# A fused decoder step: the front end in another order, norm sums as matmuls, and half-array matmuls in pairs

### What does this kernel compute?

```python
h = rms_norm(x, g_mix)
z = h @ w_in               # columns: u | v | q | k | v | gate_A | gate_B
u  = gelu(u);  vg = layer_norm(gelu(v))
y_A = u * (tril(w_s) @ vg + b_s)                        # per 128-position chunk, 8 groups of 64
q, k = rotary(q), rotary(k)
y_B = sink_softmax(q @ k.T * HEAD_DIM ** -0.5, band) @ v   # 8 heads of 64, 2 K/V heads, window 128
x = x + (sigmoid(ga) * (y_A @ w_pa) + sigmoid(gb) * (y_B @ w_pb)) @ w_o
x = x + conv_ffn(rms_norm(x, g_ffn))                    # 1024 -> 2 x 3072 -> 1024
y = rms_norm(x, g_final)
```

### What does the change do?

The weight chunks come as Q, gating values, K/V, U, gates. K/V becomes a split chunk, and three gates (3, 5, 7) are whole in place of K/V, the second U chunk and gate 0. The sums of squares of the first norm go straight from the squares to eight matmuls with a matrix of ones; before, VectorE reduced them first. K and V are made from normalised inputs, and ScalarE takes over the gain of the previous block. The gating values are transposed and normalised before the scores. The scores of the two K/V heads alternate between the upper and the lower 64 rows of the array; P.V and the mixing write 64-column halves of it in turn. The splits are spread over other places in the lists of ScalarE and VectorE.

```diff
-C_Q, C_KV, C_GV, C_U, C_GB, C_GA = 0, 2, 3, 5, 7, 11
+C_Q, C_GV, C_KV, C_U, C_GB, C_GA = 0, 2, 4, 5, 7, 11
...
-WHOLE = tuple(range(C_U)) + (C_U + 1, C_GB, C_O) + tuple(C_UP + j for j in UP_WHOLE)
+GATE_WHOLE = (3, 5, 7)
+WHOLE = tuple(range(C_KV)) + tuple(C_GB + i for i in GATE_WHOLE) + (C_O,) + tuple(C_UP + j for j in UP_WHOLE)
...
-GATE_HI_SPLITS, GATE_LO_SPLITS = (2, 2, 0, 2, 3, 1, 0, 0, 2), (2, 0, 3, 1, 1, 2, 2)
+GATE_HI_SPLITS = (1, 1, 1, 1, 1, 1, 1, 2)
+SOFTMAX_LO_SPLITS, GATE_LO_SPLITS = (1, 1, 0), (0, 1, 1, 1, 1, 1, 1)
...
+        sp.dma_start(Xp[:, :, :], x_prev).then_inc(x_in[2], 16)
         load_w(1)
...
-        sp.dma_start(Xp[:, :, :], x_prev).then_inc(x_in[2], 16)
         sp.dma_start(ropesb[:, :, :], rope).then_inc(rope_in, 16)
+        load_w(3)
+        load_w(4)
...
-        load_w(3)
+        load_w(5)
+        sp.dma_start(lnvb[:, :, :], lnv).then_inc(lnv_in, 16)
...
+        for k in range(KT):
+            last = A(H0[:, k, T:TK], Xp[:, k, :], ACT.Copy, scale=colsb[:, 0, k:k + 1])
+        last.then_inc(gp_rdy, 1)
         norm_root(2, slice(T, TK))
+        split_h(1)
...
+        act.wait_ge(hp_rdy, 1)
+        A(Hph[:, :, :], H0[:, :, T:TK], ACT.Copy, scale=X_UP).then_inc(hp_hi, 1)
+        split_hi(2)
+
+        act.wait_ge(w_used, C_GV + 2)
+        A(gvT[:, :, :], PH[:, 4:6, :, 0:T].rearrange("p b h c -> p (b h) c"), ACT.Gelu_apprx_tanh).then_inc(gv_rdy, 1)
+        split_hi()
         act.wait_ge(w_used, C_KV + 1)
...
+        A(Vt[:, :], PS[:, 3, 0:TK], ACT.Copy, scale=back(C_KV)).then_inc(v_ev, 1)
         split_hi()
...
+        gate(0)
+        softmax(1)
         act.wait_ge(nmE_done, 1)
...
-        V.tensor_reduce(ssum[:, 0:T], sq1[:, :, 0:T].rearrange("p k t -> p t k"), AX.X, ALU.add).then_inc(ss_done, 1)
+        for i in range(2):
+            t = slice(4 * i, 4 * i + 4)
+            dve.wait_ge(x_in[i], 16)
+            TT(H0[:, t, 0:T], X[:, t, :], colsb[:, 0, t].unsqueeze(2).broadcast_to([P, 4, T]), ALU.mult)\
+                .then_inc(h0_rdy, 1)
         norm_mean(1, slice(0, T), 7)
         norm_rstd(1, slice(0, T))
...
-        dve.wait_ge(sq_done, 3)
-        V.tensor_reduce(ssum[:, T:TK], sq1[:, :, T:TK].rearrange("p k t -> p t k"), AX.X, ALU.add).then_inc(ss_done, 1)
         norm_mean(2, slice(T, TK), 6)
         norm_rstd(2, slice(T, TK))
...
+        dve.wait_ge(gp_rdy, 1)
+        TT(H0[:, :, T:TK], H0[:, :, T:TK], rstd[:, T:TK].unsqueeze(1).broadcast_to([P, KT, P]), ALU.mult)\
+            .then_inc(hp_rdy, 1)
+        split_h(1)
...
+        dve.wait_ge(hp_rdy, 1)
+        dve.wait_ge(hp_hi, 1)
+        STT(Hpl[:, :, :], H0[:, :, T:TK], X_UP, Hph[:, :, :], ALU.mult, ALU.subtract).then_inc(hps_rdy, 1)
...
+        split_lo(2)
+        dve.wait_ge(k_swap, 1)
+        STT(K[:, 0:TK], PS[:, 2, 0:TK], back(C_KV), ropesb[:, 0, :], ALU.mult, ALU.mult).then_inc(k_cos, 1)
+        link(STT(Ksw[:, :], Ksw[:, :], back(C_KV), ropesb[:, 1, :], ALU.mult, ALU.mult))
+        dve.wait_ge(k_cos, 1)
+        TT(K[:, 0:TK], K[:, 0:TK], Ksw[:, :], ALU.add).then_inc(k_rdy, 1)
...
+
+        dve.wait_ge(gvt_done, 1)
+        for i, (n, bank) in enumerate(((P, 0), (EX, 5))):
+            link(V.bn_stats(bst[0:n, i, :], PS[0:n, bank, :]))
+            link(V.bn_aggr(mv[0:n, i, :], bst[0:n, i, :]))
...
+        dve.wait_ge(lnv_done, 1)
+        link(newton(lnr[:, 0, :], lnr[:, 1, :], lnr[:, 2, :], lnr[:, 2, :], lns_done, 1))
+        dve.wait_ge(lnv_in, 16)
...
+            TT(v[:, :], v[:, :], lnvb[0:n, 1, :], ALU.add).then_inc(vn_rdy, 1)

...
         TS(Pe[:, :], Pe[:, :], stE[:, 5:6], None, ALU.mult).then_inc(pnE_done, 1)
-
-        dve.wait_ge(gvt_done, 1)
-        for i, (n, bank) in enumerate(((P, 0), (EX, 5))):
...
-        last.then_inc(ya_mix, 1)
-        dve.wait_ge(ya_mix, 1)
-        dve.wait_ge(u_rdy, 2)
-        TT(YA[:, :, :], YA[:, :, :], U[:, :, :], ALU.mult).then_inc(ya_rdy, 1)
-
-
         dve.wait_ge(conv_in, 32)
...
+        def squares(n, ks, bank, c):
+            for k in ks:
+                last = MM(PS[:, bank, c], ones[:, :], sq1[:, k, c], start=k == 0, stop=k == KT - 1)
...
+        pe.wait_ge(sq_done, 1)
+        squares(1, range(0, 4), 7, slice(0, T))
+        pe.wait_ge(sq_done, 2)
+        squares(1, range(4, KT), 7, slice(0, T))
...
-        pe.wait_ge(ss_done, 1)
-        MM(PS[:, 7, 0:T], ones[:, :], ssum[:, 0:T], start=True, stop=True).then_inc(stat_done, 1)
+        pe.wait_ge(sq_done, 3)
+        squares(2, range(KT), 6, slice(T, TK))
         pair(C_Q + 1, 1, gained)
-        wait_w(C_KV)
...
+        wait_w(C_KV)
+        pe.wait_ge(hs_rdy, 1)
+        for h in range(2):
+            for k in range(KT):
+                parts(C_KV, h * KT + k, PS[:, 2 + h, 0:T], Hh[:, k, :], Hl[:, k, :], k == 0, k == KT - 1)
+        pe.wait_ge(hps_rdy, 1)
+        for h in range(2):
...
+        pe.wait_ge(v_done, 2)
+        pair(C_U, 6, own, Hh, Hl)
...
+        pe.wait_ge(gv_rdy, 1)
...
+        last.then_inc(gvt_done, 1)
+
+        pair(C_U + 1, 7, own, Hh, Hl)
...
+        pe.wait_ge(k_rdy, 1)
         pe.wait_ge(v_ev, 1)
-        pe.wait_ge(q_rdy, 1)
-        TR(PS[:, 0, blk(0)], Vt[:, 0:P], ident[:, :])
-        TR(PS[:, 0, blk(1)], Vt[:, T:TK], ident[:, :])
...
-        for g in range(KVH):
-            if g == 1:
-                pe.wait_ge(gv_rdy, 1)
-            for r in range(GRP):
+        for r in range(GRP):
+            for g in range(KVH):
                 last = MM(PH[:, 1 + 2 * g + r // 2, r % 2, :], Q[rows_of[g], r, 0:P],
                           K[rows_of[g], :].rearrange("p (a c) -> p a c", a=2)[:, :, 0:P], start=True, stop=True)
-            last.then_inc(s_done, 1)
-
...
+        last.then_inc(s_done, 1)
...
         gate(0)
+        pe.wait_ge(vn_rdy, 2)
+        TR(PS[:, 0, blk(0)], Vt[:, 0:P], ident[:, :])
+        TR(PS[:, 0, blk(1)], Vt[:, T:TK], ident[:, :])
+        TR(PS[0:EX, 0, blk(2)], Vt[:, P:T], ident[:, :]).then_inc(vt_done, 1)
+        pe.wait_ge(qz_rdy, 1)
+        pe.wait_ge(kc_rdy, 1)
+        qz = Qz[:, :, :].rearrange("p e h -> p (e h)")
+        MM(PS[0:ER, 5, 0:T], qz, K[:, 0:T], start=True, stop=True)
+        MM(PS[0:ER, 5, T:T + P], qz, Kc[:, 0:P], start=True, stop=True).then_inc(se_done, 1)
+        gate(1)
         probs(0)
-        gate(1)
+        gate(2)
         probs(1)
-        gate(2)
-
-        for g in range(KVH):
-            pe.wait_ge(pt_rdy, g + 1)
-            if g == 0:
-                pe.wait_ge(vn_rdy, 1)
-            for kt in range(2):
-                last = MM(PS[:, g, :], V2[:, kt, :], PT[:, g, kt, :], start=kt == 0, stop=kt == 1)
-            last.then_inc(pv_done, 1)
         gate(3)
+
+        pe.wait_ge(pt_rdy, 2)
+        pe.wait_ge(v_rdy, 1)
+        for kt in range(2):
+            for g in range(KVH):
+                last = MM(PS[rows_of[g], g, :], V2[:, kt, HD * g:HD * g + HD], PT[:, g, kt, :],
+                          start=kt == 0, stop=kt == 1)
+        last.then_inc(pv_done, 2)
+
+        pe.wait_ge(tri_done, 1)
+        for a in range(4):
+            for e in range(2):
+                MM(PS[rows_of[e], 3, blk(a)], vn[:, HD * (2 * a + e):HD * (2 * a + e) + HD], ws[:, 2 * a + e, :],
+                   start=True, stop=True)
+        for a in range(4):
+            for e in range(2):
+                last = MM(PS[rows_of[e], 4, EX * a:EX * a + EX], vnE[:, HD * (2 * a + e):HD * (2 * a + e) + HD],
+                          wsE[:, 2 * a + e, :], start=True, stop=True)
+        last.then_inc(mix_done, 1)
...
-        pe.wait_ge(ya_mix, 1)
+        pe.wait_ge(ys_rdy, 2)
         branch(C_PB, 0, YB, YBh, YBl)
-        pe.wait_ge(ys_rdy, 2)
```

More of the change, by code:

```diff
@@ L89, in build @@
     ident, ones, warm = sb("ident", [P, P]), sb("ones", [P, P]), sb("warm", [P, 1])
-    ropesb = sb("ropesb", [P, 2, TK])
+    ropesb, ropeq = sb("ropesb", [P, 2, TK]), sb("ropeq", [P, 2, T])
     K, Ksw = sb("K", [P, 2 * T]), sb("Ksw", [P, TK])
@@ L127, in build @@
                           for i, n in enumerate(("YBh", "YBl", "YAh", "YAl")))
+    Hph, Hpl = (at(n, [P, KT, P], R_S + 64 + i * size(KT // 2, P), F16) for i, n in enumerate(("Hph", "Hpl")))
+    assert 64 + 2 * size(KT // 2, P) <= 4 * size(2, T)
     R_A = R_S + 4 * size(2, T)
@@ L172, in build @@
         sem("h0_rdy"), sem("rstd_rdy"), sem("h_rdy"), sem("h_hi"), sem("hs_rdy"))
+    gp_rdy, hp_rdy, hp_hi, hps_rdy, rq_rdy = (
+        sem("gp_rdy"), sem("hp_rdy"), sem("hp_hi"), sem("hps_rdy"), sem("rq_rdy"))
     q_cos, q_swap, q_rdy, k_cos, k_swap, k_rdy, v_ev, vt_done, v_rdy = (
@@ L261, in _ @@
         sp.dma_start(Vc[:, :], v_cache).then_inc(cache_in, 16)
-        load_w(4)
-        sp.dma_start(lnvb[:, :, :], lnv).then_inc(lnv_in, 16)
-        load_w(5)
+        load_w(6)
         sp.dma_start(ws[:, :, :], ws_t).then_inc(ws_in, 16)
@@ L267, in _ @@
         sp.dma_start(bs[:, :, :], bs_t).then_inc(bs_in, 16)
-        load_w(6)
+        for c in range(7, 9):
+            load_w(c)
         sp.dma_start(cpar[:, :, :, :], conv_par).then_inc(conv_in, 16)
```

(209 more changed lines are left out.)

15 lines of the change are left out of this document (1 added, 14 removed).

### Where does the old version spend its time?

One profiled execution on the slowest core, in us unless ns is written; L12 is line 12 of the kernel. 1 busy time (PEld: TensorE's weight loads), 2 busy tenths in 40 slices (PEclk: granted clock), 3 DMA queues, 4 the chain that ended last, 5 costly groups with the idle time before them and its releaser, 6 DMA issues.

```text
span 228.5 us, 6275 instructions; the slowest of 8 cores (225.5 to 228.5 us)
## 1 busy us (share of the span) xinstructions
PE 212.5 (93%) x2670; PEld 203.9 (89%) x2670; DVE 188.3 (82%) x359; ACT 155.7 (68%) x249; POOL 26.6 (12%) x53
## 2 busy tenths in 40 slices
PE   8579996999999999999999999999999999999950
PEld 7479994799878999999999999999999998999950
DVE  2437868949979899795989999999988899899573
ACT  3301737899679649505459899899987995888430
POOL 0000001000000000000001250615544121000000
PEclk9999997699999999999999999999999999999996
DMA  5999999999999999959999999999999999993002
GB/s 162 219 345 309 337 329 307 353 328 347 336 340 316 349 278 323 326 194 301 316 333 344 318 317 334 327 321 351 326 344 336 336 338 338 323 340 132 3 0 94
DMA packets 12350, 66.65 MB, mean 292 GB/s; under 512 B 1800, under 2 KB 3617, under 8 KB 4898
## 3 DMA queue, kind: packets, MB, share of 16 engines
q1 hardware_dynamic: 12178, 66.23, 88.1%
q10 hardware_dynamic: 144, 0.01, 0.1%
HBM read 65.03 MB, written 1.21 MB: 290 GB/s over the span
## 4 chain that ended last, share of the span: by engine, by line
PE 67%; DMA 12%; DVE 9%; SPq 6%; ACT 3%; issue 2%; DVEq 0%; ACTq 0%
PE PS L787 17%; PE PS L792 15%; PE PS L794 14%; PE PS L793 14%; DMA W<-in_w_all 12%; DVE Wl L494 4%; DVE cc L731 2%; PE PS L856 2%; PE PS L899 2%; SPq L241 1%; SPq L261 1%; PE PS L915 1%; ACT Wh L310 1%; PE PS L885 1%; SPq L253 1%
## 5 line engine op out<-in xcount | busy, mean ns | idle before, releaser
L494 DVE SCALAR_TENSOR_TENSOR Wl<-W,Wh 128x2048 f16<-128x2048 f32 x40 | 91.6, 2299 | 6.5 <-ACT Wh L310 6.4
L310 ACT ACTIVATE Wh<-W 128x2048 f16<-128x2048 f32 x40 | 75.2, 1900 | 7.4 <-DMA W<-in_w_all 7.3
L787 PE MATMUL PS<-H,W 128*128 128x131 f32 (+1 forms) x608 | 72.1, 276 | 3.6 <-DMA W<-in_w_all 3.6
L787 PEld LDWEIGHTS PS<-H,W 128*128 128x128 f32 x608 | 69.8, 189 | 4.5 <-DMA W<-in_w_all 4.3
L792 PE MATMUL PS<-Hh,Wh 128*128 128x131 f16 x336 | 60.6, 224 | 0.1
L793 PE MATMUL PS<-Hl,Wh 128*128 128x131 f16 x336 | 60.6, 222 | 0.0
L794 PE MATMUL PS<-Hh,Wl 128*128 128x131 f16 x336 | 60.6, 223 | 0.0
L792 PE MATMUL PS<-Gh,Wh 128*128 128x131 f16 x192 | 33.9, 223 | 0.5 <-DVE Gl L742 0.5
L476 POOL TENSOR_TENSOR cc<-cc,cq 128x2 f32<-128x2 f32 x24 | 19.4, 809 | 127.9 <-ACT cc L433 127.9
L792 PEld LDWEIGHTS PS<-Hh,Wh 128*128 128x128 f16 x336 | 32.9, 98 | 1.1 <-issue 0.9
L794 PE MATMUL PS<-Gh,Wl 128*128 128x131 f16 x192 | 33.9, 221 | 0.0
(11 more groups left out here) (192 smaller groups left out, 283.3 us busy)
## 6 DMA issues: line engine op xcount, KB each, us to landing
W<-in_w_all SPq DMA_DIRECT2D x58, 1024.0 KB, 11.8
W<-in_w_all SPq DMA_DIRECT2D x2, 512.0 KB, 6.9
X<-in_x_own SPq DMA_DIRECT2D x2, 262.0 KB, 4.5
out_y<-X SPq DMA_DIRECT2D x4, 131.0 KB
Xp<-in_x_prev SPq DMA_DIRECT2D x1, 512.0 KB, 14.8
lnvb<-in_lnv SPq DMA_DIRECT2D x1, 512.0 KB, 14.9
ws<-in_ws_t SPq DMA_DIRECT2D x1, 512.0 KB
bs<-in_bs_t SPq DMA_DIRECT2D x1, 262.0 KB, 16.7
```

Source lines behind the costliest of these rows:

```text
L310: A(Wh[:, s % NH, :], W[:, c % NW, :], ACT.Copy, scale=W_UP).then_inc(hi_done, 1)
L494: STT(Wl[:, s % NH, :], W[:, SPLIT[s] % NW, :], W_UP, Wh[:, s % NH, :], ALU.mult, ALU.subtract)\
L787: return MM(out, W[:, c % NW, blk(i)], x, start=first, stop=last)
```

### How long did it take before?

| | |
|---|---|
| timed, median of 3 (lowest to highest) | 230.15 us (229.02 to 230.85) |
| span of the profiled execution, slowest core | 228.5 us (cores 225.5 to 228.5) |
| busy: TensorE matmul, VectorE, ScalarE, GpSimd | 212.5, 188.3, 155.7, 26.6 us |
| moved by DMA | 66.65 MB, 292 GB/s mean |
| TensorE busy, 0 to 10, 10 to 20, 20 to 30, 30 to 40 us | 6.92, 8.33, 9.86, 7.85 us |
| granted TensorE clock, 30 to 40 and 40 to 50 us | 0.85 and 0.80 (1.00 in the other stretches of 10 us up to 100 us) |

### Faster or slower?

The edit cost 11.1% of the run time.

The changed kernel takes 255.3 us (median) against 230.15 us: a ratio of 1.111, with a 95% interval of 1.107 to 1.115. It is 25 us slower. All times and ratios here are of undisturbed executions; in some others of the changed kernels two or four cores came in 13 to 23 us behind the rest.

A forecast was written before the change was run, and what follows sets the result against it. The prediction took TensorE to bound the kernel: 8 to 10 us saved against 12 to 14 us of new waits, with a lower clock possibly adding 3. It forecast 233 us, range 223.5 to 238.5.

The forecast's parts named there:

- What the front end gains or loses there reaches the end almost in full: Whole kernel: TensorE, busy 212.5 of 228.5 us, hardly waits after the front end, so front-end changes carry through to the end.
- The front end as a whole: Front end: new waits of 12 to 14 us against 8 to 10 saved; a lower clock could add 3 us.
- The four waits that I named: TensorE idle before K/V (about 4 us), U's second chunk (about 1.5), gate 1 (4 to 5) and gate 2 (2 more).
- The sums of squares as matmuls: First norm on TensorE: sixteen norm matmuls fall into time in which TensorE waits for weights anyway.
- K/V would wait about 4 us: K/V after the gating values: load lands near 27.4 us, start near 31.5, gating values end near 27.7; about 4 us idle.
- The second U chunk would wait about 1.5 us: U's second chunk: waits on VectorE for the rotary of K, about 1.5 us.
- Gate 1 would wait 4 to 5 us: Gate 1, the dearest wait: split behind gating norm and masking on VectorE, about 10 us in all; TensorE 4 to 5 idle.
- Gate 2 would wait 2 us: Gate 2, after gate 1's wait: TensorE idle 2 us more.
- P.V and scores would take half the time: Attention on TensorE: paired scores about 2 us instead of 1.99 plus 3.78; P.V half of 3.65 us.
- With the lower clock avoided, 8 to 10 us would be saved: TensorE front end: scores, P.V, mixing (some 1.5 us), split K/V (about 1 us) and avoided lower clock save 8 to 10 us.

### Why was the prediction wrong in size and right in direction?

The main cause, shown: one split too many in ScalarE's list ahead of the conversion of the merged activations. The retuned lists put 16 weight splits there instead of 15, and the sixteenth is of a chunk whose buffer is the first output chunk's. So ScalarE waited until TensorE had used that chunk and the load had come (8.75 us), and TensorE, which needed the conversion for the next chunk, stood still for 12.6 us and went on at half clock. With that one split taken out the kernel takes 242.8 us instead of 255.3; with one put into the kernel before, that one takes 243.1 us instead of 230.4.

Point by point, against the forecast of 233 us (223.5 to 238.5):

- "What the front end gains or loses there reaches the end almost in full" was the step that failed. It took the stages behind the front end as unchanged. Their code is, but what stands there is fixed by running counts: a split means "the next one", and the new counts shift which chunk that is. The branches started 9.6 us late, and the second output chunk 22.0 us.
- The front end as a whole was the second step that failed, in its size: waits of 12 to 14 us against 8 to 10 saved, with up to 3 for the clock, come to 2 to 9 us slower. I took 3, and 9.6 us were measured where the branches start. Even without the extra split the time, 242.8 us, lies above the range. (The four waits that I named, 4, 1.5, 4 to 5 and 2 us, add to 11.5 to 12.5, not to 12 to 14.)
- The sums of squares as matmuls were put at nothing, as falling into time in which TensorE waits for weights anyway. They stand ahead of Q in TensorE's list and wait for the second half of the inputs (4.2 us in the slowest core), and Q started at 10.5 us instead of 7.3 (medians).
- K/V would wait about 4 us after the gating values, for its load and its split: 2.39 us in the trace, and not for the load. ScalarE had its half of the split done at 28.5 us; VectorE began the other half at 30.4, behind the rotary of Q. That K/V started near the 31.5 us that were forecast (31.6 in the median, 32.8 in the slowest core) was luck.
- The second U chunk would wait about 1.5 us: 1.59 us.
- Gate 1 would wait 4 to 5 us for its split behind the gating norm and the masks: 5.12 us, for that reason. Ahead of it the transposes of V waited a further 2.24 us for the normalised gating values, a wait that the forecast did not have. Gate 2 would wait 2 us: 0.25 us.
- P.V and scores would take half the time: P.V went from 3.65 us to 1.94, and two groups of scores, at 1.99 us each at the full clock, became 2.00 us for both. The Trainium skill, "TensorEngine Tiling (Array Packing)", section "Theoretical Speedup", gives up to 2x for a dimension of 64 or less; the trace agrees, with 1.9 to 2.0x.
- With the lower clock avoided, 8 to 10 us would be saved. It was not avoided: between 60 and 76 us the granted clock was 0.79 on average (1.00 before), after the 5.12 us wait, and gate 1 took 5.4 us instead of 3.0.

The direction came out for a reason that the forecast had: without the extra split the kernel is still 5.5% slower, by new waits in the front end. The stage starts say where. Gate 0 starts no later than before (49.4 against 49.6 us, medians), so up to there the shorter scores pay for the late start of Q and the waits of K/V and U, but for 1.1 us of small matmuls that now come later. Gate 2 starts 9.5 us late. Between the two lie the 2.24 and the 5.12 us of waiting, the 2.4 us that gate 1 loses at the lower clock, and those small matmuls, less 1.7 us for gate 0, which is split now, and for one group of transposes that comes later. From gate 2 to the branches both kernels take about 25.4 us: P.V and the mixing give 3.9 us back, and the gates 3, 5 and 7, used whole, take 0.8 us more each, and that group of transposes 0.9. This is read from the traces; the terms were not tested one by one.

What is left when the extra split is out (242.8 us) comes in good part from VectorE's list between the keys and gate 1: there VectorE works for 20 us with one pause of 0.9 us while TensorE waits. Beginning the gating norm, with the second U chunk's split, in the 6.8 us in which VectorE waits for the keys gave 4 us back (238.3 us); leaving out the norm of three positions gave about 2 us (240.8 us), which the noise does not clearly separate from nothing; using K/V whole gave nothing. The other 8 us over the kernel before were not taken apart by runs.

Where the good part went: P.V and mixing in halves, put alone into the kernel before, made it 1.0% faster (0.983 to 0.996 of its time). In the changed kernel the longer whole gates and the waits swallowed that.

### What carries over to other kernels?

Where work is placed by running counts ("the next split goes here"), count after every change which item each place takes, and ask what frees its buffer: an item whose load waits for a buffer still in use further down the chain holds up all that stands behind it for the length of a load, here 8.75 us and two conversions. Read the far side of the kernel as well as the stage that was changed. And when work is moved from one place in a full engine's list to another, look for that engine's own gap, and put it there.

### What did the runs show of the hardware?

The pause of TensorE cost more than its length. With the 12.6 us pause the granted clock fell to 0.50 (115 to 125 us, and 0.68 on average up to 130), and the three split output chunks took 11.0 us from their first matmul to their last, against 8.3 us before (99.2 to 107.5): 2.7 us on top of the pause. With the extra split put into the kernel before, a pause of 10.8 us was followed by 0.50 as well, and the same chunks took 10.8 us; with it taken out of the changed kernel there was no such pause, the clock stayed at 1.00, and they took 8.3 us.

Halves of the array worked side by side in float32: 8 instructions of 64 columns for P.V took 1.94 us, 8 of 128 columns 3.65 us.
